# A decoder layer on eight cores: attention and ConvFFN in one block, with the mix, the splits and part of the output product placed inside the attention

## The diff under test

The third stage no longer opens a block: every engine runs on from the attention into it. The pooling mix (four matmuls) and the splits of seven of the eight chunks are placed among the attention's steps, as are the splits of the first two output weight tiles, all on VectorE. The output product does seven chunks of tile 0 and of tile 1, then the eighth chunk of both, then the other tiles whole. ScalarE and VectorE no longer wait at the head of the attention for the stores of keys and values to land; the tails have four buffers, and the DMA queue waits for the stores later. The loads of x, of the norms and of the first up-projection weights are issued inside the attention. The x splits of the projection move to other items, and the list of items is reordered at its end. In the LayerNorm the mean has a semaphore of its own, and is copied and squared ahead of the second moment's end. Semaphores of the first stage that are spent are used again with an offset (`was`).

```diff
-    ITEMS += [(6, 1), (6, 3), (6, 4), (6, 5), (7, 1), (7, 3), (6, 6), (6, 7), (7, 4), (7, 5), (7, 6), (7, 7)]
+    ITEMS += [(6, 1), (6, 3), (6, 4), (6, 5), (6, 6), (7, 1), (7, 3), (6, 7), (7, 4), (7, 5), (7, 6), (7, 7)]
     GATES_AT = ITEMS.index((GROUPS - 1, 3))
-    X_AT = ((4, 6), (4, 5))
-    X_EARLY = (GROUPS - 2, 5)
+    X_AT = ((3, 5), (5, 6))
+    X_EARLY = (GROUPS - 2, 6)
...
+    MIX_AT = [PAIRS * (g + 3) + 4 for g in range(G)]
+    EARLY_AT = {PV_LAG + 4 * PAIRS + 6: 0, PV_LAG + 4 * PAIRS + 7: 1, PV_LAG + 7 * PAIRS + 4: 2}
+    WO_AT = (STEPS + 7, STEPS + 9)
...
+            for name in ("k_stored1", "v_stored0", "v_stored1", "own_stored", "stored"):
+                sp.wait_ge(keep["stores"][name], stores[name])
             load_v(0, 0)
             store_tail(2)
...
+            def mix(g):
+
+                if g == 0:
+                    pe.wait_ge(keep["wp_in"], 32)
+                nc.tensor.matmul(ps_m[:, 0:EC], keep["wp"][:, g, :], e[:, AC + g, :], start=True, stop=True).then_inc(s["mixed"], 1)
+
             def turn_top(h):
                 pe.wait_ge(s["top_done"], h + 1)
+                if 1 <= h - 3 <= G:
+                    pe.wait_ge(s["early_hi"], was["early_hi"] + 2 * (h - 3))
...
+                if t in MIX_AT:
+                    pe.wait_ge(s["mlo_done"], h)
+                    mix(MIX_AT.index(t))
...
-            for name in ("stored", "k_stored1", "v_stored0", "v_stored1"):
-                act.wait_ge(keep["stores"][name], dict(keep["stage_a_stores"])[name])
+            act.wait_ge(keep["stores"]["stored"], dict(keep["stage_a_stores"])["stored"])
             tail_high(0)
...
+            def split_mixed(g):
+                scale = keep["psc"][:, g:g + 1]
+                dve.wait_ge(s["mixed"], was["mixed"] + g + 1)
+                nc.vector.tensor_scalar(e_hi[AC + g][:, :], ps_m[:, 0:EC], scale, None, ALU.mult).then_inc(s["mix_hi"], 1)
+                dve.wait_ge(s["mix_hi"], was["mix_hi"] + g + 1)
+                nc.vector.scalar_tensor_tensor(e_lo[:, AC + g, :], ps_m[:, 0:EC], scale, e_hi[AC + g][:, :].bitcast(F32),
+                                               ALU.mult, ALU.subtract).then_inc(s["early_hi"], 2)
+
+            def split_heads(c):
+
+                dve.wait_ge(s["heads_done"], 2 * c + 2)
+                nc.vector.tensor_copy(e_hi[c][:, :], e[:, c, :]).then_inc(s["early_hi"], 1)
+                dve.wait_ge(s["early_hi"], was["early_hi"] + SPLITS[c])
+                nc.vector.tensor_tensor(e_lo[:, c, :], e[:, c, :], e_hi[c][:, :].bitcast(F32), ALU.subtract).then_inc(s["early_hi"], 1)
+
+            def wo_high(n):
+                if n == 0:
+                    dve.wait_ge(s["l2_done"], PAIRS * 6)
+                dve.wait_ge(keep["wo_in"], 16 * DC)
+                nc.vector.tensor_copy(wo_hi[:, n, :, :], wo_raw[:, n, :, :]).then_inc(s["wo_hi_early"], 1)
+
+            def wo_low(n):
+                dve.wait_ge(s["wo_hi_early"], was["wo_hi_early"] + n + 1)
+                nc.vector.tensor_tensor(wo_lo[:, n, :, :], wo_raw[:, n, :, :], wo_hi[:, n, :, :].bitcast(F32), ALU.subtract)\
+                    .then_inc(s["wo_lo_early"], 1)
...
+                if t in MIX_AT:
+                    split_mixed(MIX_AT.index(t))
+                if t in EARLY_AT:
+                    split_heads(EARLY_AT[t])
+                if t in WO_AT:
+                    wo_high(WO_AT.index(t))
+                if t - 1 in WO_AT:
+                    wo_low(WO_AT.index(t - 1))
...
+            sp.wait_ge(keep["products"], TILES // 2 * 6)
             sp.dma_start(xr[:, :, :], io["x_own"][:, :, MAXW:]).then_inc(s["x_in"], 16)
             sp.dma_start(norm[:, :, :], io["norm_t"]).then_inc(s["x_in"], 16)
+            sp.wait_ge(keep["keys_free"], TILES // 2 * 7)
             for n in range(UR):
                 load_up(n)
...
+                mean_sum = nc.tensor.matmul(ps[:, SUMS[L][1], 0:T], share[:, :], xr[:, n, :], start=False, stop=n == DC - 1)
+                if n == DC - 1:
+                    mean_sum.then_inc(s["mean_done"], 1)
...
-            pe.wait_ge(keep["wp_in"], 32)
-            for g in range(G):
-                nc.tensor.matmul(ps[:, 4 + g, 0:T], wp[:, g, :], e[:, AC + g, :], start=True, stop=True).then_inc(s["pool_mixed"], 1)
-            pe.wait_ge(s["share_set"], 1)
-            for n in range(DC):
-                pe.wait_ge(s["wo_lo_done"], n + 1)
-                if n >= 2:
-                    pe.wait_ge(s["summed"], n - 1)
-                for i, c in enumerate(ORDER):
-                    if n == 0 and c < AC:
-                        pe.wait_ge(s["att_lo"], c + 1)
-                    elif n == 0:
-                        pe.wait_ge(s["pool_lo"], c - AC + 1)
-                    last = three_passes(nc, ps[:, y_bank(n), 0:T], wo_hi[:, n % 2, c, :], wo_lo[:, n, c, :], e_hi[:, c, :], e_lo[:, c, :],
-                                        i == 0, i == DC - 1)
-                last.then_inc(s["y_done"], 1)
+            def out_products(n, chunks, first, final):
+                for c in chunks:
+                    last = three_passes(nc, ps[:, y_bank(n), 0:T], wo_hi[:, n % 2, c, :], wo_lo[:, n, c, :], e_hi[c][:, :], e_lo[:, c, :],
+                                        first and c == ORDER[0], final and c == chunks[-1])
+                if final:
+                    last.then_inc(s["y_done"], 1)
+
+            pe.wait_ge(keep["split"], keep["split_was"] + keep["splits"])
+            for n in range(2):
+                pe.wait_ge(keep["wo_first"], keep["wo_first_was"] + n + 1)
+                out_products(n, ORDER[:-1], True, False)
+            pe.wait_ge(s["share_set"], was["share_set"] + 1)
+            pe.wait_ge(s["att_lo"], was["att_lo"] + 1)
+            for n in range(2):
+                out_products(n, ORDER[-1:], False, True)
+            for n in range(2, DC):
+                pe.wait_ge(s["wo_lo_done"], was["wo_lo_done"] + n - 1)
+                pe.wait_ge(s["summed"], was["summed"] + n - 1)
+                out_products(n, ORDER, True, True)
                 after(0, n)
...
-            act.wait_ge(wo_in, 16 * DC)
-            wo_round(0)
-            for g in range(G):
-                act.wait_ge(s["pool_mixed"], g + 1)
-                nc.scalar.activation(e_hi[:, AC + g, :], ps[:, 4 + g, 0:T], ACT.Copy, scale=psc[:, g:g + 1]).then_inc(s["pool_hi"], 1)
-            for c in range(AC):
-                nc.scalar.copy(e_hi[:, c, :], e[:, c, :]).then_inc(s["att_hi"], 1)
-            wo_round(1)
+            act.wait_ge(keep["wo_in"], 16 * DC)
             for n in range(2, 7):
                 wo_round(n)
...
+                dve.wait_ge(s["mean_sq"], was["mean_sq"] + L + 1)
+                nc.vector.tensor_copy(mean[:, :], ps[:, SUMS[L][1], 0:T]).then_inc(s["mean_ready"], 1)
+                dve.wait_ge(s["moments"], was["moments"] + L + 1)
                 nc.vector.scalar_tensor_tensor(var[:, :], ps[:, SUMS[L][2], 0:T], EPS, t1[:, :], ALU.add, ALU.subtract).then_inc(s["var_ready"], 1)
-                nc.vector.tensor_copy(mean[:, :], ps[:, SUMS[L][1], 0:T]).then_inc(s["mean_ready"], 1)
...
-            wo_rest(0)
-            for g in range(G):
-                dve.wait_ge(s["pool_hi"], g + 1)
-                nc.vector.scalar_tensor_tensor(e_lo[:, AC + g, :], ps[:, 4 + g, 0:T], psc[:, g:g + 1], e_hi[:, AC + g, :].bitcast(F32),
-                                               ALU.mult, ALU.subtract).then_inc(s["pool_lo"], 1)
-            for c in range(AC):
-                dve.wait_ge(s["att_hi"], c + 1)
-                nc.vector.tensor_tensor(e_lo[:, c, :], e[:, c, :], e_hi[:, c, :].bitcast(F32), ALU.subtract).then_inc(s["att_lo"], 1)
-            wo_rest(1)
-            dve.wait_ge(s["x_in"], 32)
+            dve.wait_ge(keep["heads"], H)
+            nc.vector.tensor_copy(e_hi[AC - 1][:, :], e[:, AC - 1, :]).then_inc(s["att_hi"], 1)
+            dve.wait_ge(s["att_hi"], was["att_hi"] + 1)
+            nc.vector.tensor_tensor(e_lo[:, AC - 1, :], e[:, AC - 1, :], e_hi[AC - 1][:, :].bitcast(F32), ALU.subtract).then_inc(s["att_lo"], 1)
+            dve.wait_ge(s["x_in"], was["x_in"] + 32)
...
-            first, second = stage_project(nc, io, sc, keep, ctx), stage_attention(nc, io, sc, keep, ctx)
+            first, second, third = (stage(nc, io, sc, keep, ctx) for stage in (stage_project, stage_attention, stage_ffn))
             block = ctx.enter_context(nc.Block())
 
             @block.sync
             def _(sp):
                 first.sync(sp)
                 second.sync(sp)
+                third.sync(sp)
...
-        keep["at"] = ffn_at
-        stage_ffn(nc, io, sc, keep)
```

More of the change, by code:

```diff
@@ L110, with __init__ @@
 class Link:
-    def __init__(self, eng, sem):
-        self.eng, self.sem, self.n = eng, sem, 0
+    def __init__(self, eng, sem, n=0):
+        self.eng, self.sem, self.n = eng, sem, n
     def __call__(self, ins):
@@ L324, in stage_project @@
         s = {n: m.sem(n) for n in names}
```

(102 more changed lines are left out.)

176 lines of the change are left out of this document (79 added, 97 removed).

## The computation

```python
p = x @ w_in                                   # q | k | v | forget logits | pooling channels
att = forgetting_attention(q, k, v, c)         # 8 heads x 64, logits q.k/8 + c[t] - c[s], causal
pool = causal_window_means(u, (2, 4, 8, 16)) - u
mixed = einsum('btgc,gce->btge', pool, w_pool) * pool_scale
mix = concat(att, mixed) @ w_out               # 1024 x 1024
x1 = LayerNorm(alpha * x + mix)
h = x1 @ w_up + b_up                           # causal depthwise conv of width 3, gelu(gate) * val
x2 = LayerNorm(alpha * x1 + (gelu(gate) * val) @ w_down)
```

## The kernel as it stood

| | |
|---|---|
| time | 755.2 us |
| profiled execution | 756.74 us; span of its slowest core 754.7 us |
| spans of the cores | 743.5 to 754.7 us |
| TensorE busy | 690.9 us (92%), 5341 matmuls |
| VectorE, ScalarE, GpSimd busy | 497.1, 378.6, 295.4 us |
| granted TensorE clock, mean of the core | 0.969 of full speed |

### Profiler output for the unedited kernel

One profiled execution on the slowest core, in us unless ns is written; L12 is line 12 of the kernel. 1 busy time (PEld: TensorE's weight loads), 2 busy tenths in 40 slices (PEclk: granted clock), 3 DMA queues, 4 the chain that ended last, 5 costly groups with the idle time before them and its releaser, 6 DMA issues. The chain is left out here.

```text
span 754.7 us, 14167 instructions; the slowest of 8 cores (743.5 to 754.7 us)
## 1 busy us (share of the span) xinstructions
PE 690.9 (92%) x5341; PEld 665.9 (88%) x5341; DVE 497.1 (66%) x874; ACT 378.6 (50%) x728; POOL 295.4 (39%) x408
## 2 busy tenths in 40 slices
PE   3999999999989998999899999869599999999992
PEld 2989999999978897988798999868499999999991
DVE  3754856678656765565567775658879999847515
ACT  3345544444344454312365556645378878745312
POOL 0027222122013323001376767506759776541033
PEclk9999999999999999899899999989799999999997
DMA  8989896776658799628776755051456656427401
GB/s 229 253 227 185 232 268 205 214 209 215 185 182 237 239 262 271 176 71 197 263 202 179 233 147 215 29 179 58 143 173 191 187 177 178 131 89 265 151 2 58
DMA packets 74071, 137.88 MB, mean 183 GB/s; under 512 B 8780, under 2 KB 50284, under 8 KB 74004
## 3 DMA queue, kind: packets, MB, share of 16 engines
q1 hardware_dynamic: 64708, 103.16, 46.1%
q0 software_dynamic: 9296, 33.82, 16.2%
HBM read 112.98 MB, written 23.96 MB: 181 GB/s over the span
## 5 line engine op out<-in xcount | busy, mean ns | idle before, releaser
L146 PE MATMUL C_ps_all<-C_x_hi,C_u_hi 128*128 128x266 f32 x352 | 101.5, 288 | 8.9 <-POOL C_x_lo L2182 8.9
L148 PE MATMUL C_ps_all<-C_x_hi,C_u_lo 128*128 128x266 f32 x352 | 101.2, 288 | 0.0
L147 PE MATMUL C_ps_all<-C_x_lo,C_u_hi 128*128 128x266 f32 x352 | 101.1, 287 | 0.0
L1394 PE MATMUL B_ps_l<-B_qa,B_ka 128*128 128x258 f32 (+2 forms) x256 | 73.2, 308 | 6.7 <-DMA B_qb<-B_mrow 3.6
L146 PE MATMUL A_ps_b<-A_wv_hi,A_x_hi 128*128 128x264 f32 (+1 forms) x240 | 71.9, 300 | 5.9 <-DVE A_x_lo L829 4.0
L146 PEld LDWEIGHTS C_ps_all<-C_x_hi,C_u_hi 128*128 128x128 f32 x352 | 67.2, 191 | 9.3 <-issue 9.3
L146 PE MATMUL A_ps_a<-A_x_hi,A_wk_hi 128*128 128x256 f32 (+1 forms) x256 | 73.9, 289 | 0.6 <-DVE A_kst L878 0.6
L1657 POOL TENSOR_TENSOR B_p_lo<-B_p,B_p_hi 128x516 fp32r<-128x516 f32 x45 | 60.0, 1336 | 36.9 <-ACT B_p_hi L1499 36.8
L148 PE MATMUL A_ps_a<-A_x_hi,A_wk_lo 128*128 128x256 f32 (+1 forms) x256 | 72.1, 282 | 0.0
L147 PE MATMUL A_ps_a<-A_x_lo,A_wk_hi 128*128 128x256 f32 (+1 forms) x256 | 72.0, 281 | 0.0
L1204 POOL DMA_INDIRECT A_cache<-cache_k,A_idx x32 | 30.3, 948 | 102.4 <-PE A_ps_t L510 69.7
(11 more groups left out here) (307 smaller groups left out, 2289.1 us busy)
## 6 DMA issues: line engine op xcount, KB each, us to landing
C_u_raw<-w_up_t SPq DMA_DIRECT2D x44, 512.0 KB, 4.8
C_wd_raw<-w_down_t SPq DMA_DIRECT2D x16, 704.0 KB, 5.8
sc_v<-A_vst SPq DMA_DIRECT2D x12, 768.0 KB, 7.0
sc_k<-A_kst SPq DMA_DIRECT2D x16, 512.0 KB, 3.9
A_x_raw<-x_prev SPq DMA_DIRECT2D x7, 1024.0 KB, 12.5
B_va<-sc_v SPq DMA_DIRECT2D x8, 768.0 KB, 7.1
B_vl<-sc_v SPq DMA_DIRECT2D x8, 768.0 KB, 8.7
B_ka<-sc_k SPq DMA_DIRECT2D x16, 256.0 KB
```

Of the source, the lines that this page charges most:

```text
L146: nc.tensor.matmul(out, a_hi, b_hi, start=first, stop=False)
L147: nc.tensor.matmul(out, a_hi, b_lo, start=False, stop=False)
L148: return nc.tensor.matmul(out, a_lo, b_hi, start=False, stop=last)
L1394: nc.tensor.matmul(out, ka[b][:, keys], qa[:, h, cols], start=True, stop=False, skip_group_check=True)
```

## On the chip

Faster: a run takes 0.95% less time than it did.

The changed kernel is faster by 1%: the ratio to the kernel before is 0.9905, 95% interval 0.9876 to 0.9934. Its ten executions lie between 747.2 and 755.09 us, median 750.62. The kernel before, run beside it again, lies between 755.2 and 760.65 us, median 758.1, so the 755.2 us that the forecast started from was its fastest execution. Range and median of the kernel before leave out two of its ten executions, 804.43 and 818.67 us, which were slow. About 13.7 us were forecast; about 7.2 us came (0.0095 of 758.1 us).

What follows compares the result with a forecast made beforehand. TensorE was taken as the limit, 690.9 of 754.7 us busy. Gains of 7 to 8, about 4, 1 and 0.5 per LayerNorm were summed to 13.5 from 755.2, giving 741.5 us, 8 in 10 between 733 and 751.

Steps and rivals of the forecast that it cites:

- The boundary: Between attention and output product: splitting weights and seven chunks beforehand, 42 matmuls covering the last head's normalising, gains 7 to 8 us.
- The forecast wait of about 2 us for the third tile's weights: In the output product: tile 2 waits about 2 us, because the first two tiles finish and free their buffers together.
- The forecast's addition: From about 489.7 us, 42 matmuls (5.2 us), a 2 us wait, six 3 us tiles and the sums reach near 520.
- the weights of two tiles and seven of eight chunks are split beforehand: Before the output product: these splits are already done, so 42 matmuls, 5.2 us, can run from about 489.7 us.
- The extra VectorE work, about 10 us: On VectorE: with the earlier x splits, could hold back products by more than the gain, ending at 758 us.
- The x splits: In the projection: group-boundary waits cost 4.0 us; splitting one item later in the last group, earlier elsewhere, returns about 4.
- The head of the attention: First attention head's 3.6 us wait for its row loses part, since tails no longer wait for stores: 1 us.
- The LayerNorms: In each LayerNorm: copying the mean ahead of the second moment is worth 0.5 us.
- The base: The time of the kernel before from which the forecast gain was subtracted: 755.2 us.

## Looking back

### Why the prediction was right in direction and too high in size

The main cause of the outcome is an exchange. Letting TensorE go from the attention straight into the output product gained 8.6 us at that boundary, and four VectorE operations put into the end of the attention to make this possible, the splits of the first two weight tiles, cost 4.5 us of it again in the stretch where they stand. With those four operations left out that stretch took 114.2 us instead of 118.7, and the kernel took 0.9817 of the time before instead of 0.9905.

- **The boundary: right.** The forecast had 7 to 8 us from splitting weights and seven chunks beforehand and covering the last head's normalising with 42 matmuls. Measured: 26.5 to 17.9 us from the last product with V to the first LayerNorm sum. When TensorE was made to wait for the eighth chunk first, that stretch was 24.3 us and the kernel took 0.9988 of the time before. The forecast wait of about 2 us for the third tile's weights came too (2.1 us). The forecast's addition does not come out as written: 489.7 us, 48 matmuls of 0.124, a wait of 2 and six tiles of 3 make about 516 us for the LayerNorm's gathered sums, where it gives 520. On the core whose last matmuls with V start at 489.7 these sums start at 518.5.
- **The failed step: "the weights of two tiles and seven of eight chunks are split beforehand" was entered without a price.** The extra VectorE work, about 10 us, stood only as a risk that would have to outweigh the whole gain, and at nothing in the sum. What was not asked is what stands behind it in VectorE's order. There it was the copy that empties the PSUM bank of the attention's product after the seventh head: TensorE waited for it 4.5 us instead of 0.9, then ran 27 matmuls in 5 us at a granted clock of 0.61. The stretch from the first to the last product with V grew from 113.2 to 118.7 us. With the four operations moved nine steps later it was 114.2, but the boundary rose from 17.9 to 21.8 us, as the first tile now waited for its weights; with them left out, both were short (114.2 and 17.85). So neither place had room: VectorE was busy 5.00 of 5 us around the stall, and 4.9 of 5 at the boundary with the operations put late. Whether a third place would have been free was not tried.
- **The x splits: right mechanism, net somewhat under.** About 4 us were forecast, the sum of three waits at group boundaries. With the projection's old schedule put back (places of the x splits, order of items, gate steps), the way to the forget gates took 326.95 us instead of 322.1, which is 4.85 us, but the gates' steps were squeezed into one item less, their wait grew from about 1 to 3.5 us, and the stretch behind them lost 1.6 us. Net 3.25 us.
- **The head of the attention: right mechanism, too small.** A gain of 1 us was forecast, from a shorter wait for the first head's row once the tails no longer wait for stores. Against the kernel before that wait does not look shorter (2.2 to 3.8 us over the cores, 3.6 on the core read before). But with the waits for the stores put back into the changed kernel it was 4.2 to 5.9 us, and on six of the eight cores the tail's products waited another 1.1 to 1.3 us for VectorE. The stretch to the first product with V was then 29.85 us, the old value, instead of 26.85: the dropped waits were worth three times the estimate.
- **The LayerNorms: about as forecast, and lost again at the end.** 0.5 us were forecast for each. The wait behind the first fell from 8.9 to 8.4 us, its stretch by 0.25. In the second, VectorE's last operation came 0.5 us sooner after the LayerNorm's first sum (37.8 to 37.3 us on core 0), but the core's end came 5.4 us after that operation instead of 4.3. Why the end takes longer no run shows; no term of the forecast stood for it.
- **The base.** 755.2 us was a single execution; the median of the kernel before is 758.1. That shifts the time, not the gain.

In sum, the boundary, the projection and the head of the attention came to 8.6, 3.25 and 2.9 us, 14.75 instead of the 12.5 forecast for them. The term that was left out, −5.5 us within the attention, is the largest part of the shortfall: 4.5 of it are the four weight operations, and the last 1 us is put down to the other splits and the mix by subtraction only. Medians over the cores of the two profiled executions differ by 8.7 us; the ratio of all executions makes it 7.2.

### What to carry to other kernels

Work moved ahead of a boundary is paid on the engine that takes it, in that engine's order: look up which operation stands right behind the new work and who waits for it, above all a copy that frees a PSUM bank. A mean busy share of 66% said nothing about the last steps, where VectorE, with the new work, was busy 5.00 of 5 us. A hole in TensorE can cost more than its length when the granted clock falls with it: in the run in which TensorE waited for the eighth chunk first, 3.3 us of waiting cost 6.4, with 27 matmuls in the 5 us behind it at a clock of 0.57. Not every hole does: after the wait of 2.1 us for the third tile's weights in the changed kernel the next 5 us held 42 matmuls at 1.00.

### What the runs showed of the hardware

The same VectorE split of 128x1024 took 1.23 us while GpSimd stood still (with the weight splits put late) and 1.22 and 1.75 us in the changed kernel, where GpSimd was splitting too; and GpSimd's own operation of 128x258, 0.74 to 0.99 us otherwise, took 2.65 us for two beside the first of them. GpSimd's timeline of core 1 in the changed kernel (start, duration), then VectorE's two splits there:

```profile
473.14 0.97 POOL L1721 TENSOR_TENSOR B_p_lo<-B_p,B_p_hi 128x258 fp32r<-128x258 f32 x1 [0.39 <-ACT B_p_hi L1538]
474.36 2.65 POOL L1721 TENSOR_TENSOR B_p_lo<-B_p,B_p_hi 128x258 fp32r<-128x258 f32 x2 [0.24 <-ACT B_p_hi L1538]
477.72 0.76 POOL L1721 TENSOR_TENSOR B_p_lo<-B_p,B_p_hi 128x258 fp32r<-128x258 f32 x1 [0.71 <-ACT B_p_hi L1538]
```

```profile
474.33 1.22 DVE L1669 TENSOR_TENSOR K_wo_lo<-K_wo_raw,B_wo_hi 128x1024 fp32r<-128x1024 f32 x1
...
477.81 1.75 DVE L1669 TENSOR_TENSOR K_wo_lo<-K_wo_raw,B_wo_hi 128x1024 fp32r<-128x1024 f32 x1
```

In both pairs the engine that started second took longer: at 474.3 us VectorE began 0.03 us ahead and kept its 1.22 us while GpSimd's two took 2.65; at 477.7 us GpSimd began 0.09 us ahead and kept its 0.76 us while VectorE took 1.75. The Trainium skill, in "SBUF — State Buffer", section "SBUF: two separate sides", says that VectorE with two SBUF inputs and GpSimd take a shared pair of ports by an exclusive lock, one blocking the other for a whole instruction; the trace agrees in kind, in these two pairs, but no run here isolates the lock.
